# Expert weights through one circle of 18 places, experts in fours with an fp32 one-hot gather and scatter, a shorter router chain, and the last step by column halves

### Which function is being tuned?

```
h = modulate(rmsnorm(x, norm_ffn_g), sh_f, sc_f)               # 256 x 1024
lg = h @ w_rg + b_rg ; pg = softmax(lg) ; top group of 4       # 4 groups of 8 experts
le = h @ w_re + b_re ; top 2 experts inside the chosen group   # softmax of the two logits
comb = (probability of the group) x (weights of the two)       # 256 x 32
for each expert e of 32:
    act = silu(h @ w_gate[e]) * (h @ w_up[e]) * comb[:, e]     # w_gate, w_up: 1024 x 256
    y  += act @ w_down[e]                                      # w_down: 256 x 1024
x = x + gt_f * y ; out = rmsnorm(x, norm_final_g)
```

### What was edited?

- **Places.** 18 places, 12 ring buffers and slots 0, 1, 2, 3, 5 and 7 of the arena, are used as one circle (`PLACES`). Piece n (in the order gate, up, down of each step, four experts each) goes to place n mod 18. The first 18 wait for what frees their place (`FREE`), a later one for the projection that has used the piece 18 before it (one counter, `expert_used`, counts gate, up and down of every step).
- **Gather and scatter.** One-hots are made for four experts (128 slots). `x_normal` and the results are used in fp32 without halves: `XhT`, `XlT`, `Yh`, `Yl` are gone. The one-hots for the scatter now carry the token's weight, so that one product with the gate row (L1860 before) makes `e_out`. PE gathers all of step s+1 and adds step s-1 between the gate and the up projection of step s.
- **Router chain.** The place matmuls skip a block of zeros (3 instead of 4), `position_mm` comes before the count, the overflow arithmetic and the table of extra chunks come after the second step's one-hots, the zero matmuls are 8 instead of 20. `norm(5)` transposes instead of multiplying by the identity.
- **Loop.** The eight steps are written out; `more` is loaded on PE, ACT and DVE before step 7 instead of before step 0.
- **Last step.** Its four down pieces are loaded as column halves, all first halves and then all second halves (2 KB rows instead of 8 KB), multiplied, scaled and added by halves; DVE adds banks 0, 2, 1, 3, and ACT's squares follow in that order.

```diff
+        ring = [sb(f"ring{n}", SLOT, at=ring_at + 4 * SLOT * n)[:, :] for n in range(3 * RING)]
+        w_raw, w_hi, w_lo = ring[0:RING], ring[RING:2 * RING], ring[2 * RING:3 * RING]
+        PLACES = [w_raw[0], w_raw[1], slot(2), slot(3), slot(7), w_hi[0], w_lo[0], w_raw[2], slot(0), w_raw[3], slot(5),
+                  w_hi[1], w_lo[1], w_hi[2], w_lo[2], w_hi[3], w_lo[3], slot(1)]
+
+        def expert_place(step, j, b):
+
+            return PLACES[(12 * step + 4 * j + b) % len(PLACES)]
...
+            def out2(n):
+                return PIECES - RING + n
+            FREE = [low_of(out2(0)), low_of(out2(1)), (used, IN2 + 8), (used, IN2 + 8), (sem("pool_mm"), 4),
+                    (used, out2(0) + 1), (used, out2(0) + 1), low_of(out2(2)), (sem("av_mm"), TT), low_of(out2(3)),
+                    (sem("att_tp"), 2), (used, out2(1) + 1), (used, out2(1) + 1), (used, out2(2) + 1), (used, out2(2) + 1),
+                    (used, out2(3) + 1), (used, out2(3) + 1), (sem("position_mm"), 1)]
+
+            def free(step, j, b):
+
+                n = 12 * step + 4 * j + b - len(PLACES)
+                sp.wait_ge(*(FREE[n] if n < 0 else (sem("expert_used"), n // 4 + 1)))
+
+            def expert_load(step, j, b, v):
+
+                free(step, j, b)
+                sp.dma_start(expert_place(step, j, b).rearrange("p (o n) -> p o n", o=1), w_expert[j][:, bass.ds(v, 1), :]
+                             ).then_inc(sem(f"w_in{j}{step % 2}"), 16)
+
+            for step in range(STEPS):
+                for j in range(3 if step < STEPS - 1 else 2):
+                    for b in range(FOUR):
+                        expert_load(step, j, b, FOUR * step + b)
+            for half in range(2):
...
+                    if half == 0:
+                        free(STEPS - 1, 2, b)
+                    rows = w_expert[2][:, EXPERTS - FOUR + b, :].rearrange("p (k n) -> p k n", k=2)
+                    at = slice(512 * half, 512 * (half + 1))
+                    sp.dma_start(expert_place(STEPS - 1, 2, b).rearrange("p (k n) -> p k n", k=2)[:, :, at], rows[:, :, at]
+                                 ).then_inc(sem("w_in_half" if half == 0 else "w_in21"), 16)
...
+                def slots_of(dst, compare, shift):
+
+                    step(in_slot, place, per_token(shift), ALU.add)
+                    do(dve.scalar_tensor_tensor(in_slot, place, float(CAP), in_slot, compare, ALU.mult))
+                    settle()
+                    step(of_choice, sel12, in_slot.unsqueeze(1).to_broadcast([P, 2, TT, EXPERTS]), ALU.mult)
+                    do(dve.tensor_reduce(dst, of_choice, AX.X, ALU.add))
+                    settle()
...
+                def next_one_hot(step):
+
+                    buf = step % 2
+                    do(weighted(buf))
+                    settle()
+                    dve.tensor_scalar(Gr[buf], Gw[buf], 0.0, None, ALU.is_gt).then_inc(sem("one_hot"), 1)
+
+                def advance():
+
+                    do(dve.tensor_scalar(slots12, slots12, float(QUAD), None, ALU.subtract))
+                    settle()
+                weighted(0).then_inc(sem("slot_weights"), 1)
+                dve.wait_ge(sem("slot_weights"), 1)
+                advance()
+                next_one_hot(1)
...
+                    for s_ in range(t + 1):
+                        ins = pe.matmul(ps[:, 7, EXPERTS * t:EXPERTS * (t + 1)], cum[:, s_, P * t:P * (t + 1)],
+                                        chosen[:, s_, :], start=s_ == 0, stop=s_ == t)
+                ins.then_inc(sem("position_mm"), 1)
                 for s_ in range(TT):
-                    ins = pe.matmul(ps[:, 7, 64:64 + EXPERTS], cc("ones"), chosen[:, s_, :],
-                                    start=s_ == 0, stop=s_ == TT - 1)
-                ins.then_inc(sem("position_mm"), 1)
-                for n in range(20):
+                    ins = pe.matmul(ps[:, 6, 0:EXPERTS], cc("ones"), chosen[:, s_, :], start=s_ == 0, stop=s_ == TT - 1)
+                ins.then_inc(sem("count_mm"), 1)
+                for n in range(8):
...
+                def gather(step, part):
+
+                    banks, ks = (FIRST_BANKS, KT // 4) if step == 0 else ((4, 5), KT // 2)
+                    for f in range(ks):
+                        k = ks * part + f
+                        for t in range(TT):
+                            ins = pe.matmul(ps[:, banks[part], QUAD * f:QUAD * (f + 1)], x_normal[:, t, P * k:P * (k + 1)],
+                                            tiles(Gr[step % 2], TT)[:, t, :], start=t == 0, stop=t == TT - 1)
                     ins.then_inc(sem("gather_mm"), 1)
...
+                    if step:
+                        pe.wait_ge(sem("e_out"), 2 * step)
                         for half in range(2):
...
+                    if not last:
+                        next_gather(step + 1)
+                    pe.wait_ge(sem("scatter_copied"), step + 1)
+                    projection(step, 1)
...
+                    for half in range(2):
+                        if step == STEPS - 1:
+                            pe.wait_ge(sem("w_in_half" if half == 0 else "w_in21"), 64 if half == 0 else 64 * (STEPS // 2))
+                        elif half == 0:
+                            pe.wait_ge(sem(f"w_in2{step % 2}"), 64 * (step // 2 + 1))
...
+                    gather(0, part)
+                for step in range(STEPS - 1):
+                    expert_step(step, False)
                 pe.wait_ge(sem("moe_index"), 1)
                 more = pe.value_load(moe_index[0:1, EXTRA:EXTRA + 1], min_val=0, max_val=EXTRA)
-                with pe.Fori(0, EXPERTS // 16) as i:
-                    two_octs(i)
+                expert_step(STEPS - 1, True)
                 with pe.If(more > 0):
-                    with pe.Fori(EXPERTS // 16, (EXPERTS + EXTRA) // 16) as i:
...
+                for half in range(2):
+                    pe.wait_ge(sem("e_out"), 2 * STEPS - 1 + half)
+                    scatter_add(STEPS - 1, half, True)
```

464 lines of the change are left out of this document (187 added, 277 removed).

### What does the profiler show before the change?

The page is one execution under the profiler, slowest core; times in us unless marked ns, Lnnn a source line. Parts: engine busy times, 40 slices in busy tenths (PEclk is TensorE's granted clock), DMA queues, the critical chain, the costliest instruction groups (busy, mean ns, idle before and its releaser), DMA issues.

```text
span 1161.9 us, 21943 instructions
## 1 busy us (share of the span) xinstructions
PE 1039.8 (89%) x9622; PEld 880.7 (76%) x9622; DVE 481.2 (41%) x739; ACT 475.6 (41%) x668; POOL 364.6 (31%) x87
## 2 busy tenths in 40 slices
PE   6999999999999998999999999999999875556565
PEld 5899889899988997889789999997978643333333
DVE  2143421101117577342467877768342722121213
ACT  5445454554556852323264443436642411111113
POOL 4778756887780333401200000001843000000000
PEclk8999999999999999999999999999999898877877
DMA  9755565556554350000249988975427669999994
GB/s 353 243 166 187 181 200 165 171 185 188 178 187 141 109 165 36 4 4 3 75 162 374 344 318 302 346 256 181 157 73 294 236 285 420 422 420 422 421 422 189
DMA packets 100156, 260.98 MB, mean 225 GB/s; under 512 B 6368, under 2 KB 61024, under 8 KB 85232
## 3 DMA queue, kind: packets, MB, share of 16 engines
q1 hardware_dynamic: 94752, 249.78, 58.9%
q10 hardware_dynamic: 5328, 10.09, 2.6%
HBM read 258.80 MB, written 1.05 MB: 224 GB/s over the span
## 4 chain that ended last, share of the span: by engine, by line
PE 77%; DMA 14%; DVE 5%; ACT 2%; issue 1%; SPq 1%; DVEq 0%; ACTq 0%
PE ps L1909 18%; PE ps L1910 18%; PE ps L1911 18%; DMA w_e<-in_w_expert_up 13%; PE ps L2669 4%; PE ps L2276 2%; PE ps L2285 2%; PE ps L1987 2%; PE ps L2289 1%; PE ps L2090 1%; SPq L521 1%; DMA raw<-in_sgu_w_in 1%; PE ps L2336 1%; PE ps L2116 1%; PE ps L2118 1%
## 5 line engine op out<-in xcount | busy, mean ns | idle before, releaser
L586 POOL TENSOR_TENSOR wlo<-raw,whi 128x2048 fp32r<-128x2048 f32 x74 | 341.8, 4632 | 489.5 <-DVE diag L1091 246.7
L1909 PE MATMUL ps<-Hh,whi 128*128 128x256 f32 x832 | 238.3, 286 | 0.0
L1911 PE MATMUL ps<-Hh,wlo 128*128 128x256 f32 x832 | 236.5, 284 | 0.0
L1910 PE MATMUL ps<-Hl,whi 128*128 128x256 f32 x832 | 236.5, 284 | 0.0
L634 ACT ACTIVATE whi<-raw 128x2048 fp32r<-128x2048 f32 x116 | 219.2, 1909 | 25.8 <-PE ps L1911 20.7
L1909 PEld LDWEIGHTS ps<-Hh,whi 128*128 128x128 f32 x832 | 160.5, 193 | 1.9 <-issue 1.4
L1910 PEld LDWEIGHTS ps<-Hl,whi 128*128 128x128 f32 x832 | 160.4, 193 | 0.8 <-issue 0.2
L1911 PEld LDWEIGHTS ps<-Hh,wlo 128*128 128x128 f32 x832 | 160.4, 193 | 0.0
L2669 PE MATMUL ps<-w_e,arena 128*32 128x256 f32 x896 | 71.9, 453 | 74.4 <-DMA w_e<-in_w_expert_up 69.2
L2669 PEld LDWEIGHTS ps<-w_e,arena 128*32 128x32 f32 x896 | 35.4, 130 | 104.6 <-DMA w_e<-in_w_expert_up 72.6
L1909 PE MATMUL ps<-whi,Fh 128*128 128x512 f32 x256 | 100.3, 392 | 0.0
(11 more groups left out here) (397 smaller groups left out, 1758.9 us busy)
## 6 DMA issues: line engine op xcount, KB each, us to landing
raw<-in_ffn_w SPq DMA_DIRECT2D x64, 1024.0 KB, 5.7
w_e<-in_w_expert_up SPq DMA_DIRECT2D x32, 1024.0 KB, 18.1
w_e<-in_w_expert_down SPq DMA_DIRECT2D x32, 1024.0 KB, 18.5
arena<-in_w_ada SPq DMA_DIRECT2D x24, 1024.0 KB, 7.2
w_e<-in_w_expert_gate SPq DMA_DIRECT2D x24, 1024.0 KB, 23.5
raw<-in_sgu_w_in SPq DMA_DIRECT2D x16, 1024.0 KB, 6.5
raw<-in_rwkv_w_rkv SPq DMA_DIRECT2D x12, 1024.0 KB, 5.2
raw<-in_sgu_w_out SPq DMA_DIRECT2D x8, 1024.0 KB, 4.8
```

Of the source, the lines that this page charges most:

```text
L586: pool.tensor_tensor(wlo[n % RING][:, :], raw[n % RING][:, :], whi[n % RING][:, :].bitcast(F32), ALU.subtract).then_inc(lo_done, 1)
L1909: pe.matmul(o, sh, mh, start=start, stop=False, skip_group_check=True)
L1910: pe.matmul(o, sh, ml, start=False, stop=False, skip_group_check=True)
L1911: return pe.matmul(o, sl, mh, start=False, stop=stop, skip_group_check=True)
```

### How fast was the old version?

| | us |
|---|---|
| median of 3 runs | 1161.36 (1161.19, 1161.36, 1165.73) |
| the profiled execution, its own time | 1163.69 |
| its span, first to last instruction | 1161.9 |
| TensorE clock granted, mean | 0.959 |
| PE, PEld busy | 1039.8, 880.7 |
| DVE, ACT, POOL busy | 481.2, 475.6, 364.6 |
| read from memory | 258.80 MB, 224 GB/s over the span |

### What was expected?

The prediction took PE as the bound to about 900 us, then the weight stream waiting on gate 0, plus a tail. Its terms, -8.9 - 9.9 + 0.5 - 5.9 = -24.2, gave 1137.2 us; 8-in-10 range 1130 to 1147.

### Did it help?

The kernel now needs 1.7% less time.

The changed kernel took 1144.52 us in the median of 4 runs (1143.70 to 1145.05), beside 1161.28 us for the kernel before in 4 (1160.65 to 1165.73): 0.9834 of its time, 95% interval 0.9813 to 0.9856. That is 16.8 us less where the sum had 24.2. Four runs of the experiments that took over 1.5% longer than the fastest of their kernel, at a lower granted clock, are left out of the medians and ratios, and the profile of experiment 7 comes from one of them.

What follows compares the result with a forecast made beforehand.

Steps and rivals of the forecast that it cites:

- the sum: Whole kernel: the four changes added up, -8.9 - 9.9 + 0.5 - 5.9 = -24.2 us.
- Term 1: From chosen experts to the end of gate 0: 8.9 us less, gate 0 ending at 928.5 (926.5 to 932).
- Term 2: Weight pieces loaded ahead of gate 0: 18 instead of 14, 4 x 2.485 = 9.9 us less.
- The stream's frame: Weight stream behind gate 0: 2 us to get going, then 2.485 us per waiting piece; the old stream ends at 1143.35.
- Term 3: Last four down pieces in 2 KB rows: 400 instead of 422 GB/s, 0.5 us more (0 to 0.6).
- Term 4: Tail behind the last landing: 12.7 us against 18.6, 5.9 less, with 0.5 for the branch over the extra part.
- L: In the tail: the landing of the stream's last byte, from which the tail's times are counted.
- the loop's row: First loop of 8 rounds: PE shows no idle time, so a taken branch cost nothing there; bounds 0 and 2.24 us.
- Rival 1: Tail: branch costs 2.24 us, the clock falls, scatter products take 7.2 instead of 3.6; price 5.3, 1142.5 us; chance 0.14.
- Rivals 2: Weight stream breaks through a late group or the circle's counter: 9.9 us back, 1147; chance 0.12 shared with late early loads.
- 3: Expert steps: PE becomes the bound, at the lower clock 37.6 us a step against 29.8; 1192 us; chance 0.03.
- 4: Early loads come late because a freeing event is later: 1148 us; chance 0.12 shared with the broken stream.

Runs made afterwards that it cites:

- experiment 7: Changed kernel with the last step's branch over the extra experts right behind down's first half, then 3 zero matmuls before the second half: 1147.59 us, ratio 0.9865.
- experiments 8: Changed kernel with the register for extra experts read before step 0 instead of before step 7, on PE, ACT and DVE: 1150.94 us, ratio 0.9881.
- 12: Kernel before with the register for extra experts read behind the loop over the experts instead of ahead of it: 1158.09 us, ratio 0.9973.
- experiment 2: Changed kernel with a circle of 14 places instead of 18 (arena slots 2, 3, 0 and 5 unused): 1154.98 us, ratio 0.9935.
- experiment 11: Changed kernel with each of the seven later gathers computed twice, 32 fp32 products more a step: 1147.42 us, ratio 0.9873.
- experiment 5: Changed kernel with SP letting at most two groups of four weight pieces be under way: 1145.46 us, ratio 0.9824.
- experiment 1: Changed kernel with the last step's four down pieces loaded whole (8 KB rows), matmuls still by column halves: 1147.08 us, ratio 0.9868.
- experiment 6: Changed kernel with 14 zero matmuls and then the branch over the extra experts ahead of the last down's second half: 1150.94 us, ratio 0.9871.
- in the second: Profile of the changed kernel run again without an edit, in the third set: 1146.28 us, ratio 0.9870.
- experiment 3: Changed kernel with 14 zero matmuls between the two halves of the last down projection: 1144.67 us, ratio 0.9848.

### Why was the prediction right, and where its sizes were off?

The frame held: the end of gate 0, a stream without a break, a tail. The span missed by 4.2 us, and each part of it has a place.

- **Term 1, the start: right, 1.1 us better.** Gate 0's issue at 927.43, forecast 928.5. The gather started at 920.04 (920.6) behind the zero matmuls and ran at full clock, 3.73 us and not 4.5. The two largest parts, the register read and the clock of gate 0, are shown by experiments 8 (6 to 7 us put back) and 12 (5.1 taken from the kernel before). The rest, some 3 to 5 us of the 9.8 that the issue gained, is the shorter chain ahead of the gather; no experiment isolates it, and it is read from the one-hot, ready at 919.17 for a forecast of 919.0. (The trace of before has 21 DVE instructions in that chain, not the 19 that I counted; the time does not hang on it.) Over the profiles whose start is unchanged this term varies by 1.6 us (23.95 to 25.59), with how much of it runs at the lower clock.
- **Term 2, the places: exact** (experiment 2, 9.94 for 9.9). PE under the stream is covered (experiment 11), with less slack at the first up projection than I had. It is busy 22.8 us a step (144.36 of 189), not 18.8, at a granted clock of 0.90.
- **The stream's frame: 1.7 us too short, an error of reading.** I took 2 us to get going and the point where the mean DMA share ends, 1143.35, for the landing. The last byte of a group lands later than that. In the kernel before, the last up pieces were landed at 1135.16, PE waiting, and four pieces more end at 1135.16 + 9.94 = 1145.1, 1.8 later than my end; the semaphore of the last down pieces has its last increment at 1145.00, which says the same. There it was hidden, since down only started at 1145.58. In after PE waits for this landing itself: 3.7 + 193.8 behind the issue, before what the next two points add. PE's last two waits for up pieces in the kernel before:

```profile
1110.29 5.42 PE L2669 MATMUL ps<-w_e,arena 128*32 128x256 f32 x64 [11.25 <-DMA w_e<-in_w_expert_up]
1135.16 4.94 PE L2669 MATMUL ps<-w_e,arena 128*32 128x256 f32 x64 [6.30 <-DMA w_e<-in_w_expert_up]
```

- **One late landing: 1.4 us, missed.** In every changed kernel the gate pieces of step 6 land 31.0 to 31.4 us behind those of step 5; the other steps that PE waits for take 29.8 to 30.2. In after the landings of gates 4 to 7, as PE's waits show them, are 1015.74, 1045.55, 1076.79 and 1106.61:

```profile
1045.55 0.45 PE L2650 MATMUL ps<-ring,arena 128*32 128x256 f32 x2 [4.61 <-DMA ring<-in_w_expert_gate]
...
1076.79 0.64 PE L2650 MATMUL ps<-ring,arena 128*32 128x256 f32 x2 [5.95 <-DMA arena<-in_w_expert_gate]
...
1106.61 5.35 PE L2650 MATMUL ps<-ring,arena 128*32 128x256 f32 x64 [4.53 <-DMA ring<-in_w_expert_gate]
```

DMA share and GB/s don't dip meanwhile, so the stream as a whole carries on and one part is late. The semaphore's increments, 64 for a group of four pieces, show how small the part is: of gate 6 in after, 63 were in by 1075.30 and the last came at 1076.75. From there to the end the last few increments of every group lag by 1.4 to 1.6 us. The kernel before has no such step (its up pieces land at 1020.87, 1050.65, 1080.46 and 1110.29), but such a lag stands at the start of the stream in both kernels (from 946.06 in after, from 951.26 before) and goes away again, in after by 1005.75, before by 1030.74. It is not the depth of the queue (experiment 5) and not the places (14 or 18, experiment 2: 1058.43 to 1089.69). In experiment 11, with a longer program on PE, it comes one group earlier, with the down pieces of step 5 (the 63rd increment at 1069.12, the last at 1070.32). So the length of PE's program does move it, and a fetch of instructions on one DMA engine is not ruled out. Its cause stays open.
- **Term 3, half rows: right in kind,** 0.7 us for 0.5 (199.77 against 199.08 in experiment 1).
- **Term 4, the tail: 14.7 us for 12.7.** This step failed: "a branch over the extra part is, for which I take 0.5". The scatter was to start at L + 2.4 and starts at L + 3.76, so 1.4 more. What stands there is the branch, and the trace has its record. In after it starts 0.07 us behind the landing, lasts 3.63 us and ends at 1130.90; the scatter follows at 1130.96. In the kernel before the same branch was there for me to read, 3.32 us, from 1146.71 to 1150.04, hidden under the down projection and the wait for DVE (to 1151.46). The branch back in the loop of the earlier trace rows takes 0.21:

```profile
L2699 PEldq COMPARE_BRANCH  x1: 3630/3630/3630, 1127.3 to 1127.3; - x1
L2706 PEldq COMPARE_BRANCH  x1: 3322/3322/3322, 1146.7 to 1146.7; - x1
L2071 PEldq COMPARE_BRANCH  x5: 207/208/232, 188.6 to 278.2; - x5
```

So the low value taken from the loop's row was the wrong neighbour, and 2.24 was near for what shows of the branch, but not for the branch. It lasts 3.4 to 3.8 us and starts 0.1 us behind the last wait (1.7 in experiment 1, with more matmuls between), and what shows is what the matmuls behind that wait don't cover: 0 with whole pieces (experiment 1), 0 to 0.6 us where the second half ran mostly at the lower clock, 1.6 to 2.0 where it ran at full clock. That is why in nine profiles the scatter lies 3.5 to 3.9 us behind the landing, whether the second half took 1.9 or 3.2 us, and 1.86 where no branch lies between (experiment 6). The trace also ties the branch to a transfer. In each of the nine a 16 KB packet of the queue of kind "instruction" starts 1.0 to 1.4 us behind the landing and takes 0.9 to 1.35, and the scatter starts 1.5 to 1.6 us behind the packet's end, though from the landing it varies between 3.49 and 3.94. What fills these last 1.5 us stays open. In the loop no such packet runs from 178 to 356 us. The rule of the Trainium skill ("Runtime: NRT & Kernel Launch", section "Instruction fetch mechanics"), by which a taken branch to code outside the fetched pages stalls until the page has come, agrees with these packets. The other 0.5 us of the tail is DVE: the second scaling stands behind the first, 1137.54 for a root that was ready at 1136.8. (The last up pieces land 10.6 us before L, not 8; the first halves are done in time all the same.)

Sum: -1.1 + 1.7 + 1.4 + 0.2 + 2.0 = 4.2, the miss in the trace.

Rival 1 gave back part. Its branch is real in each run, and longer than it said; its clock comes and goes: in the first profile the scatter ran at full clock, in the second it began at the lower one, 1.1 us more to the end. Forcing the clock up ahead of the half (experiment 3) won nothing. Rivals 2, 3 and 4 did not occur: share 1.01 throughout, a granted clock of 0.90, all 18 pieces issued by 916.52.

### What carries over to other kernels?

When a stream of transfers sets the end, take its end from the first wait that is released by a landing, not from where the mean DMA share falls; the difference, 1.8 us here, appears only once nothing hides it. A branch over a long stretch of code took PE 3.3 to 3.8 us here, even if no work in it is done, and behind a wait it starts only once the wait is over. Matmuls that are still to run cover it, and shortening them uncovers it. Taken earlier, while the weights still came in, it took 7. Price a branch by its own record in the trace, which is there even where it is hidden, and never by one inside a busy loop. And before reading 1 or 2 us from a change, cut the traces at shared events, since code ahead of them moved by 4.6 us between runs of the same instructions.
